# Transformer mixer block on 8 cores: another division of the input stage's work among ScalarE, VectorE and GpSimd

**Trace summary.** One profiled execution on the slowest core, in us unless ns is written; L12 is line 12 of the kernel. 1 busy time (PEld: TensorE's weight loads), 2 busy tenths in 40 slices (PEclk: granted clock), 3 DMA queues, 4 the chain that ended last, 5 costly groups with the idle time before them and its releaser, 6 DMA issues.

```text
span 828.3 us, 14932 instructions; the slowest of 8 cores (826.1 to 828.3 us)
## 1 busy us (share of the span) xinstructions
PE 782.2 (94%) x4672; PEld 428.3 (52%) x4672; DVE 441.8 (53%) x749; ACT 412.3 (50%) x886; POOL 329.1 (40%) x416
## 2 busy tenths in 40 slices
PE   0488999999999999999999999999999999999996
PEld 0356656665666667555544544444444444444443
DVE  2257667777787878653525458871111111111676
ACT  6497576677758766876546552221111111111444
POOL 4024527743762667156513246654343422211000
PEclk9999999999999999999999999999999999999999
DMA  8998672234215222651073141000434222210595
GB/s 223 175 247 160 99 119 37 33 61 81 40 39 95 46 34 45 116 102 28 13 139 68 52 76 28 1 27 27 102 77 81 74 50 51 51 51 1 188 304 220
DMA packets 49788, 71.66 MB, mean 87 GB/s; under 512 B 36272, under 2 KB 36528, under 8 KB 48304
## 3 DMA queue, kind: packets, MB, share of 16 engines
q0 software_dynamic: 5760, 29.62, 21.3%
q1 hardware_dynamic: 43808, 40.82, 18.3%
q10 hardware_dynamic: 144, 0.26, 0.1%
HBM read 83.54 MB, written 8.39 MB: 111 GB/s over the span
## 4 chain that ended last, share of the span: by engine, by line
PE 87%; DMA 5%; ACT 3%; issue 2%; DVE 2%; SPq 0%; POOL 0%; ACTq 0%; DVEq 0%; POOLq 0%
PE ps L353 60%; PE ps L523 10%; PE ps L664 7%; PE ps L566 5%; DMA sb_xs<-x 2%; DMA sb_wm<-wm 2%; PE ps L630 2%; PE ps L583 1%; PE ps L465 1%; PE ps L771 1%; ACT sb_junk L821 1%; PE ps L444 0%; DVE sb_xb L1140 0%; ACT sb_Tb L903 0%; PE ps L414 0%
## 5 line engine op out<-in xcount | busy, mean ns | idle before, releaser
L353 PE MATMUL ps<-sb_hxT,sb_w4s 128*128 128x512 bf16 x512 | 115.7, 379 | 0.1
L1438 DVE TENSOR_TENSOR sb_sga<-ps,sb_sga 128x512 f32<-128x512 f32 x32 | 22.1, 692 | 174.6 <-ACT sb_sgb L1101 174.6
L1100 ACT ACTIVATE sb_sga<-ps 128x512 f32<-128x512 f32 x32 | 19.1, 597 | 178.2 <-PE ps L353 178.2
L1638 POOL TENSOR_TENSOR sb_mT<-sb_sga,sb_sgb 128x512 bf16<-128x512 f32 x32 | 40.4, 1264 | 154.6 <-DVE sb_sgb L1439 154.6
L523 PE MATMUL ps<-sb_hxT,sb_wh 128*128 128x512 bf16 x384 | 89.7, 379 | 0.0
L353 PEld LDWEIGHTS ps<-sb_hxT,sb_w4s 128*128 128x128 bf16 x512 | 50.0, 98 | 60.4 <-issue 0.2
L1502 POOL TENSOR_TENSOR sb_qfb<-sb_q,sb_qdec 128x256 bf16<-128x256 bf16 x64 | 43.1, 674 | 79.9 <-DVE sb_kS L1231 58.8
L1488 POOL TENSOR_TENSOR sb_k<-sb_rtmp 128x512 bf16<-128x512 f32 x32 | 41.3, 1311 | 83.0 <-DVE sb_rtmp L1193 83.0
L566 PE MATMUL ps<-sb_hxT,sb_wh 128*128 128x512 bf16 x256 | 64.4, 379 | 0.0
L353 PE MATMUL ps<-sb_wh,sb_hxT 128*128 128x256 bf16 x512 | 62.5, 277 | 0.0
L353 PE MATMUL ps<-sb_hxT,sb_wZ 128*128 128x512 bf16 x256 | 60.4, 379 | 1.2 <-ACT sb_szb L1091 0.4
(11 more groups left out here) (169 smaller groups left out, 1437.9 us busy)
## 6 DMA issues: line engine op xcount, KB each, us to landing
sb_xs<-x SPq DMA_DIRECT2D x32, 512.0 KB, 8.1
sb_wh<-wh POOLq DMA_DIRECT2D x16, 512.0 KB, 10.3
sb_w4s<-w POOLq DMA_DIRECT2D x8, 1024.0 KB, 10.1
y<-sb_xs SPq DMA_DIRECT2D x15, 512.0 KB, 3.5
sb_wm<-wm POOLq DMA_DIRECT2D x12, 512.0 KB, 20.5
sb_wst<-wout SPq DMA_DIRECT2D x8, 512.0 KB, 4.1
sb_wU<-wB POOLq DMA_DIRECT2D x1, 2048.0 KB, 16.4
sb_wV<-wB POOLq DMA_DIRECT2D x1, 2048.0 KB, 15.4
```

What stands on the lines that cost most here:

```text
L353: last = pe.matmul(out, l, r, start=(i == 0), stop=(i == len(pairs) - 1))
L1638: pool.tensor_tensor(out=mT[:, dtile, tb * 512:(tb + 1) * 512], in0=sga[n % 2][:], in1=sgb[n % 2][:], op=ALU.add).then_inc(m_done.sem, 1)
```

**Timings so far.**

| what | value |
|---|---|
| time, median of 3 runs | 828.16 us (827.48 to 828.63) |
| profiled execution | 829.32 us, its span 828.3 us on the slowest core, core 6 |
| spans of cores 0 to 7 | 827.8, 826.8, 827.7, 826.2, 826.1, 826.4, 828.3, 826.4 us |
| mean granted TensorE clock, cores 0 to 7 | 0.995, 0.995, 0.997, 0.998, 0.997, 0.999, 0.997, 0.998 |
| busy over the span: PE, DVE, ACT, POOL | 782.2 us (94%), 441.8 (53%), 412.3 (50%), 329.1 (40%) |

**Reference program.**

```python
def reference(x, c, ctx, c_ctx, ...):
    sh_x, sc_x, gt_x = ada_modulation(c, w_mod, b_mod)        # silu(c) @ w_mod + b_mod, in three parts
    sh_c, sc_c, gt_c = ada_modulation(c_ctx, w_mod, b_mod)
    hx = rms_norm(x, norm_g) * (1.0 + sc_x) + sh_x            # 2048 x 1024
    hc = rms_norm(ctx, norm_g) * (1.0 + sc_c) + sh_c          # 256 x 1024
    lg_f, lg_b = log_sigmoid(ret_decay_fwd), log_sigmoid(ret_decay_bwd)   # one number for each of 4 heads
    k_c, v_c = parts of hc @ w_in
    s_f, s_b = context_states(k_c, v_c, lg_f, lg_b)           # 256 x 256 for each head
    q, k, v, z_a, u, v_g, z_b, g_a, g_b = parts of hx @ w_in  # 9 parts of 1024 columns
    # q, k: axial rope; retention in chunks of 128, in both directions, from s_f and s_b:
    #   scores = (q_i . k_j) * exp(lg * (i - j)), masked by i >= j (or i < j backward)
    y_a = head_group_norm(ret_f + ret_b) * silu(z_a)
    y_b = chunk_spatial_gating(u, v_g, ...) * silu(z_b)
    merged = sigmoid(g_a) * (y_a @ w_proj_a) + sigmoid(g_b) * (y_b @ w_proj_b)
    return rms_norm(x + gt_x * (merged @ w_out), final_norm_g)
```

**Patch.** It moves work of the input stage between engines and changes the order of some of it:

- of the first 1024 rows, column tile 7 is now modulated by VectorE (before: ScalarE); of block 2, column tiles 2 to 5 are VectorE's (before: 4 and 5);
- the casts of row tiles 14 to 17 to bf16 go from VectorE to ScalarE (`act_xb`);
- ScalarE computes the decays of heads 0 to 2 between the statistics of the first eight tiles, and the statistics of later tiles, evictions of v and rope tables come in another order;
- the masks of the decays and DT are computed by GpSimd (`pool_masks`), before its rope additions;
- TensorE computes the first half of v of block 1 before the first transposes of block 2, the second half behind them.

```diff
--- before.py
+++ after.py
@@ -225,7 +225,9 @@
     rope_units = [(0, 0, "k"), (0, 1, "k"), (0, 0, "q"), (0, 1, "q")] + qk_units[4:]
     rope_halves = [u + (f,) for u in rope_units for f in range(2)]
 
-    hx_dve = {0: (0, 2, 4, 6), 2: (4, 5), 3: (0, 1, 4, 5), 4: (0, 1, 4, 5)}
+    hx_dve = {0: (0, 2, 4, 6, 7), 2: (2, 3, 4, 5), 3: (0, 1, 4, 5), 4: (0, 1, 4, 5)}
+    hx_act = {0: (1, 3, 5), 2: (0, 1, 6, 7), 3: (2, 3, 6, 7), 4: (2, 3, 6, 7)}
+    xb_act = (14, 15, 16, 17)
     vhalves = [(h, b, j) for h, b in hb for j in range(2)]
 
     def ev(name, keys, step=1):
@@ -265,14 +267,15 @@
     sq_done = ev("sq_done", tiles)
     ln_done = ev("ln_done", tiles)
     rstd_done = ev("rstd_done", tiles)
-    xb_done = ev("xb_done", tiles)
+    xb_done = ev("xb_done", [t for t in tiles if t not in xb_act])
+    xba_done = ev("xba_done", xb_act)
     xtk_done = ev("xtk_done", range(8))
     xtr_done = ev("xtr_done", [(b, p) for b in (2, 3, 4) for p in range(2)])
     rope_set = ev("rope_set", blocks)
     mod_mm = ev("mod_mm", range(12))
     ab_done = ev("ab_done", range(12))
     hxd_done = ev("hxd_done", [(b, kt) for b in (0, 2, 3, 4) for kt in hx_dve[b]])
-    hxa_done = ev("hxa_done", [(b, kt) for b in (0, 2, 3, 4) for kt in range(8) if kt not in hx_dve[b]])
+    hxa_done = ev("hxa_done", [(b, kt) for b in (0, 2, 3, 4) for kt in hx_act[b]])
     t8_done = ev("t8_done", range(2))
     lg_done = ev("lg_done", [0])
     dec_done = ev("dec_done", heads)
@@ -374,6 +377,12 @@
         return (2, 3, 6, 7)[n % 4]
 
 
+    def wait_xb(eng, t):
+        if t in xb_act:
+            eng.wait_ge(xba_done.sem, xba_done[t])
+        else:
+            eng.wait_ge(xb_done.sem, xb_done[t])
+
     def pe_xtk(pe, kt):
 
         if kt == 0:
@@ -390,14 +399,15 @@
         on_dve = [kt for kt in kts if kt in hx_dve[b]]
         if on_dve:
             pe.wait_ge(hxd_done.sem, hxd_done[b, on_dve[-1]])
-        pe.wait_ge(hxa_done.sem, hxa_done[b, 4 * p + 3])
+        on_act = [kt for kt in kts if kt in hx_act[b]]
+        pe.wait_ge(hxa_done.sem, hxa_done[b, on_act[-1]])
 
     def pe_xtr(pe, b, p):
 
         rows = range(4 * b, 4 * b + 4) if b < 4 else range(16, 18)
         if p == 0:
             for t in rows:
-                pe.wait_ge(xb_done.sem, xb_done[t])
+                wait_xb(pe, t)
         if b == 2 and p == 0:
             pe.wait_ge(rope_mul.sem, rope_mul[0, 1, "k", 1])
         elif b == 2:
@@ -675,8 +685,9 @@
             pe_first(pe, kt)
         pe_pair0(pe, 1, "q")
         pe_v0(pe, 0)
+        pe_v0(pe, 1, [0])
         pe_xtr(pe, 2, 0)
-        pe_v0(pe, 1)
+        pe_v0(pe, 1, [1])
         pe_xtr(pe, 2, 1)
         pe_pair0(pe, 2, "k")
         pe_pair0(pe, 2, "q")
@@ -826,6 +837,12 @@
         act.wait_ge(ln_done.sem, ln_done[t])
         act.activation(out=rstd[:, t:t + 1], in_=lss[:, t:t + 1], func=AF.Exp, scale=-0.5).then_inc(rstd_done.sem, 1)
 
+    def act_xb(act, t):
+        act.wait_ge(rstd_done.sem, rstd_done[t])
+        act.wait_ge(xtr_done.sem, xtr_done[2, 1])
+        act.activation(out=xb[t % 8][:], in_=xs[t % 8][:], func=AF.Copy,
+                       scale=rstd[:, t:t + 1]).then_inc(xba_done.sem, 1)
+
     def act_hx0(act, kt):
         act.wait_ge(xtk_done.sem, xtk_done[kt])
         act.wait_ge(ab_done.sem, ab_done[kt])
@@ -837,7 +854,7 @@
         act.wait_ge(xtr_done.sem, xtr_done[b, p])
         w = 0 if b < 4 else 1
         for kt in range(4 * p, 4 * p + 4):
-            if kt in hx_dve[b]:
+            if kt not in hx_act[b]:
                 continue
             bank, at = xtr_bank(b, kt)
             if b < 4:
@@ -963,39 +980,45 @@
     def act_start(act):
         act.wait_ge(d_cT.sem, d_cT[0])
         act.activation(out=sc[:], in_=cT[:], func=AF.Silu).then_inc(sc_done.sem, 1)
-        act.wait_ge(ss_set.sem, ss_set[0])
-        for t in range(8):
-            act_stat(act, t)
-        for b in range(2):
-            act_rope(act, b)
-        act_hx0(act, 1)
         act_lg(act)
         act_decays(act, 0)
+        act.wait_ge(ss_set.sem, ss_set[0])
+        for t in range(4):
+            act_stat(act, t)
+        act_decays(act, 1)
+        for t in range(4, 8):
+            act_stat(act, t)
+        act_decays(act, 2)
+        act_rope(act, 0)
+        act_hx0(act, 1)
+        act_rope(act, 1)
         act_hx0(act, 3)
-        act_decays(act, 1)
+        act_decays(act, 3)
+        act_hx0(act, 5)
         act_rope(act, 2)
-        act_hx0(act, 5)
-        act_decays(act, 2)
         act_rope(act, 3)
-        act_hx0(act, 7)
-        act_decays(act, 3)
-        for t in range(8, 12):
+        for t in range(8, 11):
             act_stat(act, t)
         act_v(act, 0, 0, 0)
+        act_stat(act, 11)
         act_v(act, 0, 0, 1)
-        act_stat(act, 12)
         act_hx(act, 2, 0)
         act_v(act, 0, 1, 0)
+        act_stat(act, 12)
         act_v(act, 0, 1, 1)
         act_hx(act, 2, 1)
         for t in range(13, 16):
             act_stat(act, t)
+        act_xb(act, 14)
+        act_xb(act, 15)
         act_v(act, 0, 2, 0)
         act_hx(act, 3, 0)
         act_hx(act, 3, 1)
         act_v(act, 0, 2, 1)
         for t in range(16, 18):
             act_stat(act, t)
+        act_xb(act, 16)
+        act_xb(act, 17)
         act_v(act, 0, 3, 0)
         act_hx(act, 4, 0)
         act_hx(act, 4, 1)
@@ -1133,9 +1156,7 @@
 
     def dve_xb(dve, t):
         dve.wait_ge(rstd_done.sem, rstd_done[t])
-        if t >= 16:
-            dve.wait_ge(xtr_done.sem, xtr_done[2, 1])
-        elif t >= 8:
+        if t >= 8:
             dve.wait_ge(xtk_done.sem, xtk_done[7])
         dve.tensor_scalar(out=xb[t % 8][:], in0=xs[t % 8][:], scalar1=rstd[:, t:t + 1], scalar2=None,
                           op0=ALU.mult).then_inc(xb_done.sem, 1)
@@ -1201,16 +1222,6 @@
         dve.tensor_scalar(out=lg[:], in0=tmp8[:, 1, :], scalar1=-1.0, scalar2=None,
                           op0=ALU.mult).then_inc(lg_done.sem, 1)
 
-    def dve_masks2(dve):
-        dve.wait_ge(dec_done.sem, dec_done[H - 1])
-        dve.wait_ge(cst_set.sem, cst_set[0])
-        for h in heads:
-            dve.tensor_tensor(out=tmpE[:, h, 0, :], in0=tmpE[:, h, 0, :], in1=cmat[:, 2, :], op=ALU.mult)
-            last = dve.tensor_tensor(out=tmpE[:, h, 1, :], in0=tmpE[:, h, 1, :], in1=cmat[:, 3, :], op=ALU.mult)
-        last.then_inc(dmask_done.sem, 1)
-        dve.wait_ge(dmask_done.sem, dmask_done[0])
-        dve.tensor_tensor(out=DT[:], in0=tmpE[:, :, 0, :], in1=tmpE[:, :, 1, :], op=ALU.add).then_inc(DT_done.sem, 1)
-
     def dve_s0(dve, h, r):
         dve.wait_ge(cst_mm.sem, cst_mm[h, r])
         if h > 0:
@@ -1257,6 +1268,8 @@
                                  op0=ALU.mult, op1=ALU.add).then_inc(sf_next.sem, 1)
 
     def dve_pt(dve, h, b):
+        if h == 0 and b == 0:
+            dve.wait_ge(DT_done.sem, DT_done[0])
         dve.wait_ge(sc_mm.sem, sc_mm[h, b])
         if b >= 2:
             dve.wait_ge(o_mm.sem, o_mm[h, 4 * b - 5])
@@ -1294,6 +1307,7 @@
         dve.tensor_scalar(out=b1col[:], in0=colv[:, 8:16], scalar1=1.0, scalar2=None, op0=ALU.add)
         dve.tensor_scalar(out=colv[:, 54:60], in0=colv[:, 32:38], scalar1=-1.0, scalar2=None,
                           op0=ALU.mult).then_inc(b1_done.sem, 1)
+        dve_masks(dve)
         for t in range(8):
             dve_xb(dve, t)
         dve_ab(dve, 0)
@@ -1301,7 +1315,6 @@
         dve_ab(dve, 1)
         dve_ab(dve, 2)
         dve_hx0(dve, 2)
-        dve_masks(dve)
         dve_ab(dve, 3)
         dve_ab(dve, 4)
         dve_hx0(dve, 4)
@@ -1309,25 +1322,22 @@
         dve_ab(dve, 6)
         dve_hx0(dve, 6)
         dve_ab(dve, 7)
+        dve_hx0(dve, 7)
         dve_rope(dve, 0, 0, "k")
         dve_rope(dve, 0, 1, "k")
         for t in range(8, 12):
             dve_xb(dve, t)
+        dve_hx(dve, 2, 0)
         dve_rope(dve, 0, 0, "q")
+        dve_hx(dve, 2, 1)
         dve_rope(dve, 0, 1, "q")
-        dve_hx(dve, 2, 1)
         dve_xb(dve, 12)
         dve_xb(dve, 13)
         dve_rope(dve, 0, 2, "k")
-        dve_xb(dve, 14)
-        dve_xb(dve, 15)
         dve_rope(dve, 0, 2, "q")
         dve_hx(dve, 3, 0)
         dve_hx(dve, 3, 1)
-        dve_masks2(dve)
         dve_rope(dve, 0, 3, "k")
-        for t in range(16, 18):
-            dve_xb(dve, t)
         dve_rope(dve, 0, 3, "q")
         dve_hx(dve, 4, 0)
         dve_hx(dve, 4, 1)
@@ -1539,6 +1549,16 @@
         pool.tensor_scalar(out=cmat[:, 3, :], in0=dif, scalar1=0.0, scalar2=1.0 / 16.0, op0=ALU.is_lt,
                            op1=ALU.mult).then_inc(cst_set.sem, 1)
 
+    def pool_masks(pool):
+        pool.wait_ge(cst_set.sem, cst_set[0])
+        for h in heads:
+            pool.wait_ge(dec_done.sem, dec_done[h])
+            pool.tensor_tensor(out=tmpE[:, h, 0, :], in0=tmpE[:, h, 0, :], in1=cmat[:, 2, :], op=ALU.mult)
+            last = pool.tensor_tensor(out=tmpE[:, h, 1, :], in0=tmpE[:, h, 1, :], in1=cmat[:, 3, :], op=ALU.mult)
+        last.then_inc(dmask_done.sem, 1)
```

(6 more changed lines are left out.)

**After the run.** About level: a run takes 0.18% less time than it did.

The changed kernel takes 827.17 us (median of 18 runs, lowest 826.34), the kernel before 829.07 us in the same runs (lowest 827.22). The ratio is 0.9982, with a 95% interval of 0.9974 to 0.9989: faster by 0.18%, about 1.5 us. Of the 18 executions of each kernel three were slow, with some cores at a lowered clock throughout; ratios and means over cores leave such executions out, which is why the ratio gives 1.5 us where the medians differ by 1.9. The time lies in the predicted range, but the gain is smaller than the 2.3 us forecast: it falls just short of "faster by over 0.2%", which the forecast thought most likely, and so into "within 0.2%".

What follows compares the result with a forecast made beforehand. TensorE was taken as pacing engine, held by modulation weights up to 51 us, then short waits on other engines. Terms -1.3, -0.5, -0.7 and +0.5 sum to -2.0 us, with the clock as second term; predicted 825.9 us, range 824.2 to 828.0.

Steps and rivals of the forecast that it cites:

- faster by over 0.2%: Outcome class for the whole kernel's time against the kernel before; given a chance of 0.66.
- within 0.2%: Outcome class for the whole kernel's time, hardly different from the kernel before; given a chance of 0.27.
- the net term forecast: Gap before block 2's transposes: v matmuls of about 1.9 us fill it, transposes start some 0.6 us later, net -1.3 us.
- The wait of 0.8 us on the context's columns: Without casts 16 and 17 on VectorE before the last rope and context's columns, this TensorE wait goes: -0.7 us.
- The moves ahead of the last modulation group: Decays and column tile 7 shorten waits of about 0.6 us each; most disappears before weights that land no earlier.
- the term for new waits: New waits on VectorE and ScalarE around the columns of block 2 give back some 0.5 us.
- the spared drop: Filled gap before block 2's transposes avoids the clock drop; slowest core gains up to 1.5 us more; chance one in three.

**Why the time lay in the predicted range, and where the sum was wrong.**

**The cause.** The change moved the time by two effects. First, the casts of row tiles 14 to 17 left VectorE, where each pair took 2.5 us ahead of rope products and of the context's columns. That alone, in the kernel before, took the kernel to 0.9985 of its time, and the path from the last modulation matmuls to the context projection from 43.8 to 42.6 us on cores at full clock. Second, half of v's matmuls now fill a wait of TensorE of about 2 us. Behind that wait two of eight cores had been granted 0.50 of the clock, two more 0.81 from about its start on, and these four were 1.3 to 2.3 us later at the context than the mean of the others (part of it because their wait was longer); the slowest core sets the time. Filling the wait with 8 matmuls whose result is used nowhere took the kernel to 0.9991, and the split of v alone to 0.9989, both without a gain at full clock. The spans of the cores in all executions of these kernels fit: with the casts alone the mean of all cores and the mean of the slowest core both fell by 1.2 us, with the useless matmuls the mean core gained 0.3 us but the slowest 0.8, with the split alone 0.3 and 1.0. So the casts speed every core, and the filled wait takes away late cores.

**The effects don't simply add.** Alone in the kernel before they come to 0.0015 + 0.0010 = 0.0025, against 0.0018 measured for the whole change, which the intervals of about 0.001 to either side allow. Undone in the changed kernel they cost more: the time was 0.29% higher with the split undone, and seven of eight cores fell, and 0.23% higher with the casts put back. At full clock that is 0.9 us for the split (one core) and 1.9 us for the casts, 2.8 together, where the whole change gains 1.0. So the other moves, the columns of block 2 and the new orders, cost time unless both are there: with the casts put back a core at full clock was 0.9 us later than before, and with the split undone it was where it had been before (43.7 against 43.8 us), though the moved casts alone give 1.2 us. Which of the other moves costs what is open.

**What held.** The change acts on the path that sets the end: from the context projection to the end a core takes 731.2 to 731.7 us before and after, so what is won in the stage reaches the end but for about 0.2 us. The statistics of tile 11, put behind an eviction of v, delay the first transposes of block 2 by 0.5 us against the cores before that kept their clock, 0.2 us against all of them (forecast 0.6), and the second transposes start 1.3 us earlier than on those that kept it, the net term forecast. The wait of 0.8 us on the context's columns is gone, as forecast. The moves ahead of the last modulation group gained nothing, as its weights pace TensorE: it starts at 50.9 us in the mean of the eight cores before and after (50.91 and 50.85). GpSimd's masks, the decays and column tile 7 were not run alone; TensorE has no wait on the masks or decays in the changed kernel's first 100 us.

**What failed: the term for new waits.** The sum forecast -1.3 us for the wait filled with v matmuls, -0.5 for the casts of row tiles 14 and 15, -0.7 for those of 16 and 17 ahead of the context's columns, and only +0.5 for new waits around the columns of block 2: -2.0 in all. A core at full clock gained 1.0, or about 1.2 if the first transposes of all eight cores before are taken. Between the second transposes of block 2 and those of block 3, TensorE took 11.8 us instead of 10.4, although a wait of 0.5 us on the casts of that stretch went. So about 2.0 us were given back where 0.5 was forecast, and 1.8 of it are waits named in the trace: 0.90 and 0.75 us on VectorE's rope products and 0.16 on ScalarE. The 1.3 us of the fill were there at 67 us and spent by 79 us. The fill is only a part of the reason. With the split undone, so that the wait was unfilled again, a core at full clock still took 11.3 us for that stretch: some 0.9 us come with the other moves. Putting two columns back on ScalarE left it at 11.3 us and exchanged the first rope wait for two of 1.29 and 1.17 us on ScalarE, and cost 0.9 us: neither engine had the room.

The trace names one thing that filled VectorE. Before, it idled in this stretch until TensorE's second transposes and ScalarE's statistics were done, and the casts of row tiles 12 and 13 ran alone (core 3):

```profile
70.42 0.74 DVE L1140 TENSOR_SCALAR sb_xb<-sb_xs,sb_rstd 128x1024 bf16<-128x1024 f32 x1
72.74 0.75 DVE L1140 TENSOR_SCALAR sb_xb<-sb_xs,sb_rstd 128x1024 bf16<-128x1024 f32 x1 [1.57 <-ACT sb_rstd L827]
```

After, the same two follow directly on the last rope products of q of block 1 and fall beside GpSimd's additions (core 1):

```profile
72.36 2.53 DVE L1161 TENSOR_SCALAR sb_xb<-sb_xs,sb_rstd 128x1024 bf16<-128x1024 f32 x2
```

They take 1.0 us more, on all eight cores. VectorE of core 1 has no pause from 65.8 to 79.7 us, and the rope product for which TensorE waits 0.75 us comes right behind them. So the change took two pairs of casts out of the way of GpSimd and put another pair into it. That this is what makes the wait is argued from the order, as no run changed it alone.

**What was underrated: the clock.** The forecast gave the spared drop one chance in three, as a second term of up to 1.5 us on the slowest core. In the profiled execution every core was spared. In the profiles of eight kernels, before, after and six variants, with that wait unfilled (three kernels, waits of 1.6 to 2.9 us) 11 of 24 cores fell to 0.50 during it or right behind it; with it filled (five kernels, no single wait there above 1.3 us) none of 40 did. The two cores at 0.81 stand apart, see below. So that the time lay in the range is in part luck: the sum was about twice what a core at full clock gained, and the rest of the 1.5 us came from a clock term that was thought unlikely.

What the clock costs can be read from one group, the v matmuls of block 1. This is the changed kernel with the split undone, core 4, then the kernel before on a core that kept its clock (core 3):

```profile
65.76 5.20 PE L356 MATMUL ps<-sb_wh,sb_hxT 128*128 128x256 bf16 x32
```

```profile
63.84 1.05 PE L414 MATMUL ps<-sb_ident,sb_xb 128*128 128x128 bf16 x16 [1.57 <-DVE sb_xb L1140]
64.73 3.66 PE L353 MATMUL ps<-sb_wh,sb_hxT 128*128 128x256 bf16 x32
```

The same 32 matmuls take 5.20 us with a granted clock of 0.50 in their midst, which is the 1.2 GHz level, and 3.66 us at 1.00, the 2.4 GHz level: 1.5 us. The Trainium skill, page "TensorE: Matmul & The Clock Gate", section "What's actually happening", says that the clock gate sets the rate by how busy the engine has been recently; by that rule a filled wait keeps the rate and the result of the filling doesn't matter, and the run with matmuls of no use agrees.

**Why a cast costs VectorE so much.** A cast of 128x1024 takes VectorE 0.75 us alone. The pair ahead of the transposes of block 3 took 2.54 us while GpSimd was adding rope halves, of which the first took 1.27 us (the kernel before, core 3):

```profile
74.85 2.94 POOL L1488 TENSOR_TENSOR sb_k<-sb_rtmp 128x512 bf16<-128x512 f32 x2 [4.44 <-DVE sb_rtmp L1193]
...
75.81 2.54 DVE L1140 TENSOR_SCALAR sb_xb<-sb_xs,sb_rstd 128x1024 bf16<-128x1024 f32 x2
```

Two casts alone would be 1.5 us, so the pair is 1.0 us longer beside GpSimd; nearly all of it is in the second cast, which takes 1.75 us. On ScalarE the pair takes 2.19 us, off the path. The Trainium skill, page "SBUF — State Buffer", section "Who interferes with whom", says that VectorE in a two-port mode, which `tensor_scalar` can enter, and GpSimd exclude each other for a whole instruction; the stretched pair agrees with that, though no run here took GpSimd's work away to show it.

**What to carry to other kernels.**

A wait of the pacing engine that is filled from its own later work gives its full gain only if the engines that feed that later work have room ahead of it: follow each of them, instruction by instruction, to the next two or three meetings, since idle time that they show may only be the pacing engine's lateness. On several cores, look at each core's granted clock around such a wait as well: the time is the slowest core's, and here a wait of 2 us or more cost another 1.3 to 1.7 us in clock on the cores that fell to 0.50. Casts of VectorE that run beside GpSimd are the first to move to ScalarE when it is waiting anyway; then look in the new trace whether other casts have come to stand beside GpSimd instead. And a part of a change that pays alone is worth a run by itself: here the four moved casts gave at least as much at full clock as the whole change.

**What the runs showed of the hardware.**

- Three kernels left TensorE a wait of 1.6 to 2.9 us ahead of the first transposes of block 2, in a stage where it had been partly idle before. On 15 of their 24 cores it was 2.03 us or longer, and 11 of these were granted 0.50 during it or right behind it; of the 9 cores with 1.57 to 1.70 us none was. Length alone doesn't decide: in the kernel before core 5 waited 2.08 us and kept its clock while core 6 waited 2.03 us and fell. Waits of up to 1.3 us in the same place were followed by no drop on 40 cores of five kernels.
- The clock fell to 0.50 in another place too: on 9 of the 64 cores, between 42 and 51 us, where TensorE waits for the modulation weights; core 4 of the kernel before is one. These drops were over before the last modulation group, so the counts above don't contain them.
- Two cores of one die (0 and 1 of the kernel before) were granted 0.81, from about 61.5 to 77 us, which is neither of the two levels. By the mean clock of the window from 61 to 62 us it began on core 0 some 0.4 us ahead of the wait, so the wait didn't bring it there. The Trainium skill, page "TensorE: Matmul & The Clock Gate", section "Seeing it yourself", names a limiter of the peak current with 13/16 of the clock, which is 0.8125, and says that it takes the whole die. The value agrees; here only two of the die's four cores show it, as core 2 was granted 0.50 and core 3 the full clock. It was in no other kernel's profiled run, and what brought it is open.
